# Fp16 product splits for more of the gate/up weights of a two-layer decoder trunk

## The diff under test

The eight gate/up tiles of the first quad's second pair are loaded one head earlier than before, in front of the first pair's. In heads 2 and 3 ScalarE makes each tile's high half in the memory of the down weights, VectorE makes the low half in the tile's own memory, and ScalarE copies the high half back beside it. All four steps of that pair are then three fp16 products. The last quad's second pair now also has its last step as products; its tiles are split during that quad. The first quad's first down weights are loaded after the copies, and the next layer's dense tile 0 after the last quad's gate/up. The scaled gathered activations are made for all eight k, and part of the last combine is issued ahead of its last wait.

```diff
+FIRST_HIGH = {0: [0], 1: [1], 2: [2, 3]}
+FIRST_LOW = CX0 + 1
+FIRST_MOVE = {CB0: [0, 1], CB0 + 1: [2, 3]}
...
-        def x_pair(part, j):
-
-            return xg[:, KT - 2 + j, 2 * SLOTS:4 * SLOTS].bitcast(F16)[:, part * 2 * SLOTS:(part + 1) * 2 * SLOTS]
+        def first_parts(l, i):
+
+            tile = gu_tile(l, 0, 1, i).bitcast(F16)
+            return tile[:, D:2 * D], tile[:, 0:D]
+
+        def first_high(i):
+
+            return m_raw[:, 2 * GU_TILES + i // 2, :].bitcast(F16)[:, i % 2 * D:(i % 2 + 1) * D]
+
+        def x_pair(part, k):
+
+            return xg[:, k, 2 * SLOTS:4 * SLOTS].bitcast(F16)[:, part * 2 * SLOTS:(part + 1) * 2 * SLOTS]
...
+        HIGH_STEPS = GU_TILES + 2 + 2 * (QUADS - 1)
+        SPLIT_STEPS = GU_TILES + KT + 4 * (QUADS - 1)
+
+        def pair_ps(qd, k):
+
+            j = k % 2
+            bank = b_t if qd % QUADS else [*early_ps, num[:, 0, :], num[:, 1, :]][k // 2]
...
-                    sp.wait_ge(gu_done, (l * QUADS - 1) * 2 * KP)
+                    sp.wait_ge(gu_done, l * QUADS * 2 * KP)
...
                     if h == 0:
+                        load_gu(l, 0, 1)
+                    if h == 1:
                         load_gu(l, 0, 0)
-                    if h == 1:
-                        load_gu(l, 0, 1)
-                    if h == 2:
-                        load_down(l, 0, 0)
                 load_dense(l, DENSE - 1)
+                sp.wait_ge(first_moved, (l + 1) * GU_TILES)
+                load_down(l, 0, 0)
                 load_down(l, 0, 1)
                 for q in range(1, QUADS):
                     ahead = GU_TILES // 2 if l + 1 < DEPTH or q > 1 else GU_TILES
...
                     load_gu(l, q, 1)
                     load_down(l, q, 1)
                 if l + 1 < DEPTH:
-                    for n in range(RING - 2):
+                    for n in (1, 2, 3, 0, 4):
...
+                    if h >= HEADS - 2:
+                        mine = (h - (HEADS - 2)) * GU_TILES // 2
+                        for j in FIRST_HIGH.get(i, []):
+                            first_tile_high(l, mine + j)
+                        for j in FIRST_MOVE.get(i, []):
+                            move_first_high(l, mine + j)
...
-                    parts = kp == KP - 1 and (qd + 1) % QUADS
+                    parts = kp == KP - 1
...
+            def take_first(l, side):
+
+                for kp in (2 * side, 2 * side + 1):
+                    act.wait_ge(gathered, l * QUADS * KP + kp + 1)
+                    bank = [*early_ps, num[:, 0, :], num[:, 1, :]][kp]
+                    for j in range(2):
+                        k = 2 * kp + j
+                        ins = act.activation(xg[:, k, 0:2 * SLOTS], bank[:, j * 4 * SLOTS:j * 4 * SLOTS + 2 * SLOTS],
+                                             ACT.Copy, scale=prm(l, C_FFN + k, C_FFN + k + 1))
+                    ins.then_inc(xg_ready, 1)
+
+            def take_first_parts(l, side):
+
+                for k in range(side * KT // 2, (side + 1) * KT // 2):
+                    ins = act.activation(x_pair(0, k), pair_ps(l * QUADS, k), ACT.Copy, scale=gain_parts[:, l, k:k + 1])
+                ins.then_inc(gu_hi_ready, 1)
+
+            def first_tile_high(l, i):
+
+                act.wait_ge(*gu_landing(l, 0, 1, i))
+                act.activation(first_high(i), gu_tile(l, 0, 1, i), ACT.Copy, scale=GU_SCALE).then_inc(gu_hi_ready, 1)
+
+            def move_first_high(l, i):
+
+                act.wait_ge(gu_split, l * SPLIT_STEPS + i + 1)
+                act.activation(first_parts(l, i)[0], first_high(i), ACT.Copy).then_inc(first_moved, 1)
 
             def split_gu(qd, e):
 
                 i = GU_TILES - 2 + e
                 l, q = divmod(qd, QUADS)
                 act.wait_ge(*gu_landing(l, q, 1, i))
-                if q:
+                if q > 1:
...
-                take_gathered(l, l * QUADS, 0, early_ps)
+                take_first(l, 0)
+                take_first_parts(l, 0)
                 act.wait_ge(exp_in_ready, l + 1)
                 act.activation(small[:, 8:13, :], small[:, 0:5, :], ACT.Exp).then_inc(exp_ready, 1)
                 act.preload_act_table(ACT.Sigmoid)
-                take_gathered(l, l * QUADS, 1, [num[:, 0, :], num[:, 1, :]])
+                take_first(l, 1)
+                take_first_parts(l, 1)
...
-                            for e in range(2 if q + 1 < QUADS else 0):
+                            for e in range(2 if q else 0):
...
+            def x_low(qd, k):
+
+                l = qd // QUADS
+                dve.scalar_tensor_tensor(x_pair(1, k), pair_ps(qd, k), gain_parts[:, l, k:k + 1], x_pair(0, k),
+                                         ALU.mult, ALU.subtract).then_inc(gu_split, 1)
+
+            def last_low(l, q):
+
+                qd = l * QUADS + q
+                dve.wait_ge(xg_ready, (qd + 1) * KP)
+                for k in (KT - 2, KT - 1):
+                    x_low(qd, k)
+                for e in range(2):
+                    hi, lo = gu_parts(l, q, e)
+                    dve.wait_ge(gu_hi_ready, l * HIGH_STEPS + GU_TILES + 2 * q + e + 1)
+                    dve.scalar_tensor_tensor(lo, gu_tile(l, q, 1, GU_TILES - 2 + e), GU_SCALE, hi, ALU.mult,
+                                             ALU.subtract).then_inc(gu_split, 1)
+
+            def first_x_low(l, side):
+
+                dve.wait_ge(gu_hi_ready, l * HIGH_STEPS + GU_TILES + side + 1)
+                for k in range(side * KT // 2, (side + 1) * KT // 2):
+                    x_low(l * QUADS, k)
+
+            def first_tile_low(l, i):
+
+                dve.wait_ge(gu_hi_ready, l * HIGH_STEPS + i + 1)
+                dve.scalar_tensor_tensor(first_parts(l, i)[1], gu_tile(l, 0, 1, i), GU_SCALE, first_high(i), ALU.mult,
+                                         ALU.subtract).then_inc(gu_split, 1)
...
+                        if i == FIRST_LOW and h >= HEADS - 2:
+                            for j in range(GU_TILES // 2):
+                                first_tile_low(l, (h - (HEADS - 2)) * GU_TILES // 2 + j)
...
+                first_x_low(l, 0)
...
+                    if q == 0:
+                        first_x_low(l, 1)
                     dve.wait_ge(slot_gate_ready, (qd + 1) * 2)
                     for i in range(DOWN):
                         split_down(qd, 0, i)
+                    if 0 < q < QUADS - 1:
+                        last_low(l, q)
                     if q + 1 < QUADS:
-                        turn = l * (QUADS - 1) + q
-                        dve.wait_ge(xg_ready, (qd + 1) * KP)
-                        for j in range(2):
-                            dve.scalar_tensor_tensor(x_pair(1, j), pair_ps(qd, j), gain_parts[:, l, j:j + 1], x_pair(0, j),
-                                                     ALU.mult, ALU.subtract).then_inc(gu_split, 1)
-                        for e in range(2):
-                            hi, lo = gu_parts(l, q, e)
-                            dve.wait_ge(gu_hi_ready, turn * 2 + e + 1)
-                            dve.scalar_tensor_tensor(lo, gu_tile(l, q, 1, GU_TILES - 2 + e), GU_SCALE, hi, ALU.mult,
-                                                     ALU.subtract).then_inc(gu_split, 1)
                         gated(qd, 0)
                         fill_slots(l, q + 1)
                         if q == 1 and l + 1 < DEPTH:
...
                     else:
                         for p in range(2):
                             gated(qd, p)
+                            if p == 0:
+                                last_low(l, q)
...
+                early = range(half, ahead - 1)
+                for m in early:
+                    combine_pair(qd, m, 0)
                 pe.wait_ge(ys_lo_ready, (qd + 1) * 4)
                 for m in range(half, KT):
                     if m >= ahead:
                         pe.wait_ge(h_added, qd * KT + m - ahead + 1)
-                    combine_pair(qd, m, 0)
+                    if m not in early:
...
-            def gate_up_parts(qd):
+            def gate_up_parts(qd, kp):
 
                 l, q = divmod(qd, QUADS)
-                pe.wait_ge(gu_split, (l * (QUADS - 1) + q + 1) * 4)
+                if q == 0:
+                    pe.wait_ge(first_moved, (l + 1) * GU_TILES)
+                pe.wait_ge(gu_split, l * SPLIT_STEPS + GU_TILES + KT + 4 * q)
+                parts = [first_parts(l, kp * 2 + e) if q == 0 else gu_parts(l, q, e) for e in range(2)]
                 products = [(0, 0), (1, 0), (0, 1)]
                 for j in range(2):
-                    for x, w in products:
+                    k = 2 * kp + j
+                    for i, (x, w) in enumerate(products):
                         for e in range(2):
                             mm = pe.matmul(acc[1][e * SLOTS:(e + 1) * SLOTS, :],
-                                           x_pair(x, j)[:, e * SLOTS:(e + 1) * SLOTS],
-                                           gu_parts(l, q, e)[w][:, j * 512:(j + 1) * 512],
```

(25 more changed lines are left out.)

## The computation

```python
def hier_moe(h, w_group, b_group, w_router, b_router, w_gate, w_up, w_down):
    t = h.reshape(-1, D)
    ...
    gate = jnp.sum(jax.nn.one_hot(eid, N_EXPERTS, dtype=f32) * w[..., None], axis=1)
    hid = jax.nn.silu(jnp.einsum('nd,edf->nef', t, w_gate)) * jnp.einsum('nd,edf->nef', t, w_up)
    hid = hid * gate.astype(hid.dtype)[:, :, None]
    y = jnp.einsum('nef,efd->nd', hid, w_down)
```

## Baseline

| what | value |
|---|---|
| median of 3 runs | 653.25 us (652.4 to 653.99) |
| the profiled execution, and its span | 651.97 us, 650.2 us |
| PE busy | 639.7 us (98%) |
| DVE busy, ACT busy | 486.5 us (75%), 360.2 us (55%) |
| chain that ended last, by engine | PE 93%, DVE 5%, ACT 1% |
| a tile's high half (ACT), low half (DVE) | 1049 ns, 1229 ns in the dense phase |
| DMA, MB and mean rate | 171.15 MB, 263 GB/s |
| DMA rate in the mixture phases, per slice | 395 to 410 GB/s, 328 to 409 GB/s |
| granted PE clock | 0.998 of full speed |

### One profiled run, no edit

How to read it: one execution, slowest core, us unless ns; L and a number is a source line. 1 busy time by engine, 2 the same in 40 slices (tenths; PEclk the granted TensorE clock), 3 DMA queues, 4 the chain that set the end, 5 groups by cost and what they waited for, 6 DMA issues and landing times.

```text
span 650.2 us, 13076 instructions
## 1 busy us (share of the span) xinstructions
PE 639.7 (98%) x5194; PEld 471.4 (73%) x5194; DVE 486.5 (75%) x900; ACT 360.2 (55%) x632; POOL 90.1 (14%) x123
## 2 busy tenths in 40 slices
PE   9999999999999999999999999999999999999995
PEld 7788888888887745546368888888888884544633
DVE  7978677587584698796698775876858658879667
ACT  7765443643372576566395646444554448657634
POOL 4240120220203000000022402113011200000001
PEclk9999999999999999999999999999999999999999
DMA  8649839667451199999963498494864508999971
GB/s 325 218 162 342 309 125 403 213 221 267 130 173 55 30 395 410 408 409 409 394 235 106 154 355 325 167 414 166 320 228 151 178 0 328 409 409 408 409 302 67
DMA packets 48402, 171.15 MB, mean 263 GB/s; under 512 B 5457, under 2 KB 6737, under 8 KB 48337
## 3 DMA queue, kind: packets, MB, share of 16 engines
q1 hardware_dynamic: 48336, 170.26, 70.1%
HBM read 169.19 MB, written 1.05 MB: 262 GB/s over the span
## 4 chain that ended last, share of the span: by engine, by line
PE 93%; DVE 5%; ACT 1%; issue 0%; DVEq 0%; POOL 0%; ACTq 0%; POOLq 0%
PE acc L1848 18%; PE acc L1850 17%; PE acc L1849 17%; PE acc L2123 14%; PE num L1941 4%; PE acc L2100 3%; PE num L2100 2%; PE b_s L2028 2%; PE b_t L2028 2%; PE num L1848 1%; PE acc L1887 1%; PE num L1849 1%; PE num L1850 1%; PE b_s L2241 1%; PE acc L2136 1%; PE num L2232 1%
## 5 line engine op out<-in xcount | busy, mean ns | idle before, releaser
L1848 PE MATMUL acc<-x_parts,w_hi 128*128 128x272 f16 (+2 forms) x856 | 236.8, 277 | 0.3 <-ACT sig_m L932 0.3
L1850 PE MATMUL acc<-x_parts,w_lo 128*128 128x272 f16 (+2 forms) x856 | 236.6, 276 | 0.0
L1849 PE MATMUL acc<-x_parts,w_hi 128*128 128x272 f16 (+2 forms) x856 | 236.6, 276 | 0.0
L1213 DVE SCALAR_TENSOR_TENSOR w_lo<-raw,w_hi 128x1024 f16<-128x1024 f32 x124 | 151.9, 1229 | 28.3 <-ACT w_hi L865 28.0
L865 ACT ACTIVATE w_hi<-raw 128x1024 f16<-128x1024 f32 x124 | 126.5, 1049 | 38.8 <-DMA raw<-dense_w 38.7
L2123 PE MATMUL acc<-m_raw,x_parts 128*64 128x512 f32 x440 | 97.4, 595 | 0.0
L1848 PEld LDWEIGHTS acc<-x_parts,w_hi 128*128 128x128 f16 x856 | 83.7, 98 | 15.5 <-issue 1.3
L1850 PEld LDWEIGHTS acc<-x_parts,w_lo 128*128 128x128 f16 x856 | 83.7, 98 | 13.1
L1849 PEld LDWEIGHTS acc<-x_parts,w_hi 128*128 128x128 f16 x856 | 83.8, 98 | 13.0
L2123 PEld LDWEIGHTS acc<-m_raw,x_parts 128*64 128x64 f32 x440 | 30.7, 137 | 58.5 <-issue 58.3
L808 POOL TENSOR_TENSOR norm_buf<-norm_buf 128x272 f32<-128x272 f32 (+1 forms) x12 | 10.0, 831 | 246.4 <-ACT norm_buf L885 245.1
(11 more groups left out here) (343 smaller groups left out, 1040.1 us busy)
## 6 DMA issues: line engine op xcount, KB each, us to landing
m_raw<-moe_w SPq DMA_DIRECT2D x154, 512.0 KB, 11.7
raw<-dense_w SPq DMA_DIRECT2D x124, 512.0 KB, 5.0
raw<-moe_w SPq DMA_DIRECT2D x38, 512.0 KB, 13.6
m_raw<-dense_w SPq DMA_DIRECT2D x3, 512.0 KB, 15.0
h_t<-h_in SPq DMA_DIRECT2D x4, 272.0 KB, 4.0
out_t<-norm_buf SPq DMA_DIRECT2D x3, 256.0 KB, 2.7
raw<-dense_w SPq DMA_DIRECT2D x2, 256.0 KB, 5.3
prm_all<-params SPq DMA_DIRECT2D x2, 146.5 KB, 4.2
```

Of the source, the lines that this page charges most:

```text
L1213: dve.scalar_tensor_tensor(lo, raw_at(l, n), W_SCALE, hi, ALU.mult, ALU.subtract).then_inc(lo_done, 1)
L1848: pe.matmul(dst, hi, rhi, start=first, stop=False)
L1849: pe.matmul(dst, hi, rlo, start=False, stop=False)
L1850: return pe.matmul(dst, lo, rhi, start=False, stop=last)
```

## A guess before measuring

The prediction took the tensor engine as busy for nearly the whole span. Layer 1's 2.7 us, layer 0's about 2 and tile 0's up to 0.5, less the reordered combine, gave +4 us: 657.3 us, range 653.3 to 660.

## Timing with the edit

The edit cost 0.99% of the run time.

The kernel became slower: 659.72 us (median of five runs, 656.96 to 660.18) against 653.25 us, a ratio of 1.0099 with a 95% interval of 1.0082 to 1.0117. The profiled execution took 660.12 us, with a span of 658.4 us.

The account below looks back on a forecast made before the run.

Parts of the forecast that it names:

- a term for the reordered combine: Last combine, part issued ahead of its last wait: subtracted without a stated size before the sum of +4 us.
- The main cause: Last quads: ScalarE waits for and splits the last gate/up tile before the sigmoid, moving it from 623.88 to 627.8 us.
- When the tiles land: Last quad's last gate/up tile: lands near 316.5 us in layer 0 and near 626.7 us in layer 1.
- The saving: Six k of each first quad and two of each last as fp16 products: 1.7 us a layer, 3.4 in all.
- the dense-phase splits are free: Dense phases: splits fall where VectorE is idle, about 5 us of waiting for four 1.2 us splits, and cost nothing.
- +2.7 us in layer 1 and +2 in layer 0: Lateness from the last quads' wait chain: layer 1 ends about 2.7 us later; layer 0's chain costs about 2 us.
- the late tile 0: End of layer 0: next layer's dense tile 0, loaded after gate/up, costs up to 0.5 us more.
- two down splits on VectorE: Layer 1's last quad: two down splits push the second pair's gating from 632.8 to 636 us.
- The way to the other side: Last quads: tiles land early enough for ScalarE, the 3.4 us saving stands, about 650.5 us; chance of faster 0.13.

## Review

### Why the prediction was right, and which of its steps failed

The forecast was 657.3 us, slower, within 653.3 to 660; measured were 659.72 us, near the upper end. Direction and mechanism held. The clock was missing from the sum, the dense phases were put at nothing and weren't, and a term for the reordered combine had no source; that the sum still came near is in part luck.

**The main cause** was forecast: ScalarE works its list in order, and the change put the high halves of the last quad's last gate/up tiles ahead of the first pair's sigmoid. Those tiles land late, so sigmoid, gated hidden state and TensorE all wait for the DMA stream: TensorE idled 2.28 us in layer 0 and 3.01 us in layer 1. With only those two high halves moved behind the sigmoid the ratio fell from 1.0099 to 1.0035, with the same work on every engine and no half clock.

**When the tiles land** was worked out from the down tiles behind them: 316.5 us in layer 0 and 626.7 us in layer 1. With the last quad's half of the change alone, which leaves the stream alone, ScalarE began on the last tile at 316.42 and at 627.80 us, the latter in a layer that had started 1.40 us later, so at 626.4.

**The saving** was right: six float32 steps as products were to save 1.3 us in each first quad, and the first quads became 1.26 and 1.27 us shorter.

**That the dense-phase splits are free was wrong**, though not by the reason that was at hand. The forecast took four low halves at 1.2 us each against about 5 us of idle time; they took 5.76 us for four, but VectorE had 1.55 us more to spare there, was still idle for 1.12 us behind them, and TensorE lost nothing. What the forecast left out is ScalarE's copies of the high halves, two at a time ahead of a dense tile's high half. Timelines of the kernel after, first VectorE's next step behind the four low halves in layer 0, then a copy in layer 1; below them the same two steps of VectorE in the kernel before:
```profile
171.53 0.44 DVE L1636 SCALAR_TENSOR_TENSOR u<-acc,scratch 128x272 f32<-128x272 f32 x1 [1.12 <-PE acc L1932]
...
501.72 2.00 ACT L1027 ACTIVATE m_raw<-m_raw 128x1024 f16<-128x1024 f16 x2
503.61 1.05 ACT L882 ACTIVATE w_hi<-raw 128x1024 f16<-128x1024 f32 x1
504.70 1.23 DVE L1265 SCALAR_TENSOR_TENSOR w_lo<-raw,w_hi 128x1024 f16<-128x1024 f32 x1 [1.28 <-ACT w_hi L882]
...
510.19 0.28 PE L1930 MATMUL acc<-y_hi,w_hi 128*128 128x256 f16 x1 [0.34 <-DVE y_lo L1701]
```
```profile
171.56 0.44 DVE L1551 SCALAR_TENSOR_TENSOR u<-acc,scratch 128x272 f32<-128x272 f32 x1 [5.15 <-PE acc L1850]
...
499.67 1.21 DVE L1213 SCALAR_TENSOR_TENSOR w_lo<-raw,w_hi 128x1024 f16<-128x1024 f32 x1
```
The kernel after is 3.66 us behind the one before ahead of these copies and 4.30 us behind them. The copies at 138, 181 and 460 us cost 0.18, 0.16 and 0.51 us, the pairs of copies some 9 us ahead of each of the four next to nothing, and another 0.26 us was lost at the end of layer 0's dense phase, where TensorE waited 0.35 us for VectorE. Layer 0's dense phase became 0.6 us longer (0.38 in the table, since the profiled execution was 0.22 us ahead at 39.6 us) and the stretch up to layer 1's first quad 1.17 us; the steps of 0.18, 0.5 and 0.64 us are in the profiles of all six runs that hold the first quad's half, and not in the one that doesn't. No run moved the copies, so that they are the cause is read from these places and not tested. With the first quad's half of the change alone the time was 652.9 us against 652.27, a ratio of 1.0003: it gained 2.5 us in the quads and nothing in the end.

**A term was missing: the clock.** The sum counted only the wait. Behind idle stretches of 2.28 and 3.01 us the granted clock was 0.50 for about 3.4 us, and the steps behind them took 1.7 us longer in each layer than at full clock; part of that hid a wait for low halves that would have come anyway. With matmuls filling the waits the clock stayed at 1.00, the last quads became 1.04 and 1.20 us shorter, and the ratio fell to 1.0069. This is about 2 us. The fastest of the change's five timed executions, 656.96 us, fits: it had a mean clock of 0.998 where the slowest had 0.992.

**The sum came near partly by luck.** It had +2.7 us in layer 1 and +2 in layer 0, up to 0.5 for the late tile 0, and took some 0.7 to 1.2 us off for the reordered combine, for which no row was given. Measured, the two mixture phases became 2.76 and 3.05 us longer, 5.8 together; with the waits filled it was 4.0. So without the half clock they would have been 0.7 us below the forecast, which set off a part of the 1.55 us (0.38 and 1.17) by which the stretches up to the two first quads grew and of the 0.84 us in the tail. The reordered combine gained nothing: in layer 0 TensorE waited 0.45 us in it against 0.46 before, and in layer 1, where it hadn't waited, 0.80 us. The late tile 0 cost nothing in the change itself, by the same 0.45 us, but did where the last quad ended earlier: 1.45 us of wait with the first quad's half alone.

**A step came out in its place, but by another cause:** two down splits on VectorE were to push the second pair's gating from 632.8 to 636 us. It ended at 640.13 us in a layer that had started 4.31 us later, so at 635.8. The down splits ended at 638.56 us, and then VectorE waited 0.57 us for the second sigmoid, which had waited for TensorE, slow at half clock, and started at 638.62.

**The way to the other side**, an earlier first quad that pulls the stream forward, did not happen. SyncE's timeline after, layer 0:
```profile
230.38 3.73 SPq L709 DMA_DIRECT2D m_raw<-moe_w  x4
234.16 7.99 SPq L697 DMA_DIRECT2D m_raw<-moe_w  x12
...
303.59 4.42 SPq L709 DMA_DIRECT2D raw<-moe_w  x4
```
Before, these three issues stood at 228.96, 232.74 and 302.35 us. The first load waits for a down split that VectorE makes behind the new low parts of the activations; it came 1.4 us later, the stream stays saturated from there (406 to 415 GB/s in every 10 us from 240 to 310 us), and its last down tiles were still issued 1.24 us late 70 us on. In layer 1 they were issued at 616.69 us instead of 612.61, so 4.08 us later in a layer that had started 4.31 us later: 0.23 us forward, of 1.27. So the first quad's gain turned into more wait in the last one. Together with the half clock, which neither half brings alone, that is why the ratios were 1.0003 and 1.0042 for the halves and 1.0099 for both.

### What to carry to other kernels

When an in-order engine gets a step that waits for a load, look at what stands behind that step in its list, not only at who uses the result: put the step behind the work whose inputs are ready. The same goes for a copy ahead of a split that another engine needs. Work out when the load lands from the stream that carries it, and count a stall of the matrix engine twice, once as idle time and once for the clock that may fall behind it. A gain early in a stage whose loads run at full bandwidth is no gain in its last part unless the stream moves too.

### What the hardware showed

- The granted clock fell to 0.50, 1.2 GHz, behind idle stretches of TensorE of 2.28 and 3.01 us and stayed at 1.00 behind 0.66 and 1.74 us. The Trainium skill, page "TensorE: Matmul & The Clock Gate", section "Part 1: The HAM clock gate", names 1.2 and 2.4 GHz as the idle and the busy state of the array's clock; the traces of these four stretches agree, with 2.28 us of idleness as the shortest that took it down.
- The clock also fell without an idle stretch: in two of the profiled experiments it was 0.50 from about 214 to 217 us, at the end of layer 0's dense phase, where TensorE was busy for 2.00 of every 2.00 us before it and turned from 272-column matmuls to small ones. The first quad then began at 224.15 and 224.49 us instead of 222.7 to 223.7. Of 15 executions of the kernel before in one session, seven had a mean clock of 0.994 and took 652.8 to 653.95 us, the other eight 0.996 or more and 651.57 to 652.27; only two of the kernels' traces show such a fall, so that it is the same one there isn't shown. What makes it come in some executions isn't known.
- ScalarE stayed idle for 8.32 us up to 629.44 us, though the sigmoid's input was ready at about 626.9 (7.1 us after the quad's first gate/up matmul, where the sigmoid ran in the kernel before). The Trainium skill, page "TensorE: Matmul & The Clock Gate", section "Architectural detail: the array is 16× 32×32, not 1× 128×128", says that ScalarE and VectorE are strictly first in, first out; the trace agrees.
- Of the 16 low halves of 128 x 1024 that VectorE makes in the dense phases, with all three operands in `m_raw`, every other one took 1.22 us, as low halves elsewhere do, and the ones between 1.78 us. The slow ones are those whose high half lies in the second half of its slot. Three dense low halves with all operands in `m_raw` took 1.21 us each, so the common tensor alone isn't the reason. Which it is wasn't tried.
- A 128 x 128 float32 matmul at full clock took 0.24 us (16 in 3.84 us), as two records each.
